# A decoder trunk on one core: the two weight forms of the gated mixer's 24 units come from a casting and an adding DMA instead of from ScalarE and VectorE

## The edit

For units 96 to 119 SyncE no longer loads raw panels. GpSimd issues, for each unit, a DMA that reads the unit's 128 weight columns from HBM and casts them to fp32r into w_hi. ScalarE then writes minus w_hi into the w_lo slot, and a second DMA of GpSimd reads the same columns from HBM again and adds them onto w_lo. VectorE's subtraction for these units is gone; TensorE waits for the adding DMA in its place. The issues stand in GpSimd's program between the sums of squares, so that the adding transfer of unit t-1 is issued behind the casting one of unit t.

```diff
+        hi_cast, HI_CAST0 = ada0_in[4:8], 32
+        lo_sum, LO_SUM0 = ada0_in[0:4], (48, 48, 64, 64)
+        RAW_SKIP = 16 * (T_FF1 - T_C) // 4
...
             load_ff(0, T_FF0 // 2)
-            for part, col in ((0, D), (4, 0)):
-                with sp.Fori(0, 2) as i:
-                    two_panels(T_C // 2 + part + 2 * i, panel["in_c"], col + 512 * i)
-            with sp.Fori(0, 2) as i:
-                two_panels(T_OUTC // 2 + 2 * i, panel["out_c"], 512 * i)
             load_ff(1, T_FF1 // 2)
...
+            def unit_weights(t):
+
+                if t < T_OUTC:
+                    c0 = (D + 128 * (t - T_C)) % (2 * D)
+                    return panel["in_c"][:, :, c0:c0 + 128]
+                return panel["out_c"][:, :, 128 * (t - T_OUTC):128 * (t - T_OUTC) + 128]
+
+            def cast_hi(t):
+
+                if t < T_FF1:
+                    pool.wait_ge(unit_done, UD0 + t - 3)
+                    pool.dma_start(w_hi[:, t % 4, :, :], unit_weights(t)).then_inc(hi_cast[t % 4], 16)
+                if t > T_C:
+                    pool.wait_ge(hi_done, t)
+                    pool.dma_start(w_lo[:, (t - 1) % 4, :, :], unit_weights(t - 1), accum_op=ALU.add).then_inc(lo_sum[(t - 1) % 4], 16)
+
             for m in range(1, 7):
+                if m >= 4:
+                    cast_hi(T_C + m - 4)
                 add_squares(norm[2], m)
+            for t in range(T_C + 3, T_C + 12):
+                cast_hi(t)
             pool.wait_ge(v_dve, 5)
             pool.dma_start(out["cv_sample"][0].rearrange("b t n -> (b t) n"), vns[:, :]).then_inc(out_done, 16)
+            for t in range(T_C + 12, T_C + 21):
+                cast_hi(t)
             for m in range(1, 7):
+                if m < 5:
+                    cast_hi(T_OUTC + 4 + m)
                 add_squares(norm[3], m)
...
             def split_hi(u):
 
                 q, s = u
-                act.wait_ge(raw_in[(s // 2) % 2], 16 * q + 16)
+                if isinstance(q, int) and T_C <= 4 * q + s < T_FF1:
+                    act.wait_ge(hi_cast[s], HI_CAST0 + 16 * (q - T_C // 4 + 1))
+                    A(w_lo[:, s, :, :], w_hi[:, s, :, :].bitcast(f32), ACT.Copy, scale=-1.0).then_inc(hi_done, 1)
+                    return
...
             def split_lo(u):
                 q, s = u
+                if isinstance(q, int) and T_C <= 4 * q + s < T_FF1:
+                    if 4 * q + s == T_C:
+                        dve.sem_inc(lo_done, T_FF1 - T_C)
+                    return
                 dve.wait_ge(hi_done, 4 * q + s + 1)
...
             def unit(q, s, rhs, wait_k=None, slot=None, korder=range(KC), rows=0):
 
                 t = 4 * q + s
-                pe.wait_ge(lo_done, t + 1)
+                if isinstance(q, int) and T_C <= t < T_FF1:
+                    pe.wait_ge(lo_sum[s], LO_SUM0[s] + 16 * (q - T_C // 4 + 1))
+                else:
+                    pe.wait_ge(lo_done, t + 1)
```

More of the change, by code:

```diff
@@ L684, in _ @@
             A = nc.scalar.activation
+            act_layer = [0]
             def split_hi(u):
                 q, s = u
-                act.wait_ge(raw_in[(s // 2) % 2], 16 * q + 16)
+                if isinstance(q, int) and T_C <= 4 * q + s < T_FF1:
+                    act.wait_ge(hi_cast[s], HI_CAST0 + 16 * (q - T_C // 4 + 1))
+                    A(w_lo[:, s, :, :], w_hi[:, s, :, :].bitcast(f32), ACT.Copy, scale=-1.0).then_inc(hi_done, 1)
+                    return
+                skipped = RAW_SKIP if not isinstance(q, int) and act_layer[0] or isinstance(q, int) and 4 * q + s >= T_FF1 else 0
+                act.wait_ge(raw_in[(s // 2) % 2], 16 * q + 16 - skipped)
                 if not (isinstance(q, int) and 4 * q + s < 4):
@@ L726, in form_hi @@
                 if k in W_RAW:
-                    act.wait_ge(raw_in[p % 2], 16 * (p // 2 + 1))
+                    act.wait_ge(raw_in[p % 2], 16 * (p // 2 + 1) - (RAW_SKIP if B >= 2 else 0))
                     src = w_quarter(raw, p, *W_RAW[k])
@@ L1182, in _ @@
             norm_rstd(norm[3])
+            act_layer[0] = 1
             ff(1, T_FF1)
@@ L1645, in weight_sum @@
                 if k == 0:
-                    dve.wait_ge(raw_in[p % 2], 16 * (p // 2 + 1))
+                    dve.wait_ge(raw_in[p % 2], 16 * (p // 2 + 1) - (RAW_SKIP if B >= 2 else 0))
                 if n and k < 3:
```

## What the kernel has to compute

```
def trunk(x, c, paged, ...):
    for layer in range(DEPTH):                       # DEPTH = 2
        sh1, sc1, g1, sh2, sc2, g2 = ada_terms(c, w_ada[layer], b_ada[layer])
        h = modulate(rms_norm(x, norm_g[layer, 0]), sh1, sc1)
        if layer % 2 == 0:      # attention and short convolution
            ...
        else:                   # mixer C, the gated one
            mix, v_rows = chunk_gmlp(h, w_in_c[j], g_v[j], w_s[j], b_s[j], w_out_c[j])
        x = x + g1[:, None, :] * mix
        h = modulate(rms_norm(x, norm_g[layer, 1]), sh2, sc2)
        x = x + g2[:, None, :] * (jnp.square(jax.nn.relu(h @ w_ff1[layer])) @ w_ff2[layer])

def chunk_gmlp(h, w_in, g_v, w_s, b_s, w_out):
    u, v = jnp.split(h @ w_in, 2, axis=-1)           # w_in 1024 x 2048
    v = rms_norm(v, g_v)
    ...                                              # s: causal mix of v within chunks of 128 tokens
    return (u * s.reshape(B, T, C_WIDTH)) @ w_out, v # w_out 1024 x 1024
```

## The kernel as it stood

| | |
|---|---|
| median of 3 runs | 1335.43 us (1334.72 to 1336.03) |
| profiled execution, span | 1336.9 us |
| PE busy | 1308.7 us (98%) |
| DVE busy | 785.6 us (59%) |
| ACT busy | 534.8 us (40%) |
| POOL busy | 193.3 us (14%) |
| granted PE clock | 9 tenths or more in all 40 slices |
| chain that ended last | PE 89%, DVE 4%, DMA 2%, issue 2%, ACT 1%, POOL 1% |

### Profiler output for the unedited kernel

The page is one execution under the profiler, slowest core; times in us unless marked ns, Lnnn a source line. Parts: engine busy times, 40 slices in busy tenths (PEclk is TensorE's granted clock), DMA queues, the critical chain, the costliest instruction groups (busy, mean ns, idle before and its releaser), DMA issues.

```text
span 1336.9 us, 26135 instructions
## 1 busy us (share of the span) xinstructions
PE 1308.7 (98%) x10430; PEld 1220.3 (91%) x10430; DVE 785.6 (59%) x1511; ACT 534.8 (40%) x968; POOL 193.3 (14%) x270
## 2 busy tenths in 40 slices
PE   8999999999999999999999999999999999999997
PEld 6789877788898998998999999999999999999997
DVE  3534432676554646956954653667556488697465
ACT  3433431555333524534533331324344354454354
POOL 4200063881310200000000210002101000000000
PEclk9999999999999999999999999999999999999999
DMA  9977788214664446354252332213223313314232
GB/s 334 380 235 256 244 267 276 96 64 168 212 221 158 158 158 197 119 189 158 95 172 66 95 95 64 68 64 95 95 64 111 95 63 100 120 65 127 88 133 99
DMA packets 128833, 195.97 MB, mean 147 GB/s; under 512 B 5884, under 2 KB 104713, under 8 KB 125652
## 3 DMA queue, kind: packets, MB, share of 16 engines
q1 hardware_dynamic: 112004, 122.83, 28.4%
q0 software_dynamic: 16720, 71.64, 15.2%
HBM read 189.82 MB, written 4.62 MB: 145 GB/s over the span
## 4 chain that ended last, share of the span: by engine, by line
PE 89%; DVE 4%; DMA 2%; issue 2%; ACT 1%; POOL 1%; SPq 0%; POOLq 0%; DVEq 0%; ACTq 0%
PE gemm L2012 62%; PE gemm L2470 11%; PE gemm L2441 3%; PE aux_ps L2047 2%; PE gemm L2168 2%; DMA raw_panels<-in_w_in_ab 1%; PE stat_ps L2180 1%; PE aux_ps L2216 1%; PE stat_ps L2358 1%; ACT P L1021 1%; PE stat_ps L2116 1%; DVE w_lo L1637 1%; DMA ada_w<-in_w_ada 1%; PE aux_ps L2097 1%; DMA v_third<-in_cache_v 1%
## 5 line engine op out<-in xcount | busy, mean ns | idle before, releaser
L2012 PE MATMUL gemm<-h_split,w_hi 128*128 128x272 f32 (+1 forms) x3328 | 569.7, 293 | 3.8 <-DVE w_lo L1194 1.8
L2012 PEld LDWEIGHTS gemm<-h_split,w_hi 128*128 128x128 f32 x3328 | 470.7, 189 | 42.9 <-issue 37.0
L2012 PE MATMUL gemm<-h_split,w_lo 128*128 128x272 f32 (+1 forms) x1664 | 346.4, 289 | 0.0
L2012 PEld LDWEIGHTS gemm<-h_split,w_lo 128*128 128x128 f32 x1664 | 263.0, 188 | 0.0
L1194 DVE TENSOR_TENSOR w_lo<-raw_panels,w_hi 128x1024 fp32r<-128x1024 f32 x160 | 195.0, 1222 | 110.2 <-ACT w_hi L692 109.0
L692 ACT ACTIVATE w_hi<-raw_panels 128x1024 fp32r<-128x1024 f32 x160 | 167.6, 1052 | 177.4 <-PE gemm L2012 145.7
L2012 PE MATMUL gemm<-hid_split,w_hi 128*128 128x272 f32 x1024 | 170.6, 288 | 0.0
L2012 PEld LDWEIGHTS gemm<-hid_split,w_hi 128*128 128x128 f32 x1024 | 144.7, 188 | 0.0
L2012 PE MATMUL gemm<-hid_split,w_lo 128*128 128x272 f32 x512 | 105.8, 288 | 0.0
L2470 PE MATMUL gemm<-hid_t,w_hi 128*128 128x272 f32 x512 | 97.9, 288 | 0.5 <-DVE c_sum L1736 0.4
L2470 PEld LDWEIGHTS gemm<-hid_t,w_hi 128*128 128x128 f32 x512 | 80.1, 188 | 1.2 <-issue 1.2
(11 more groups left out here) (356 smaller groups left out, 1837.7 us busy)
## 6 DMA issues: line engine op xcount, KB each, us to landing
raw_panels<-in_w_ff SPq DMA_DIRECT2D x68, 1024.0 KB, 5.4
ada_w<-in_w_ada POOLq DMA_DIRECT2D x36, 1024.0 KB, 5.4
kv_ring<-in_cache_k SPq DMA_DIRECT2D x64, 256.0 KB, 3.5
raw_panels<-in_w_in_ab SPq DMA_DIRECT2D x12, 1024.0 KB, 12.2
kv_ring<-in_cache_v POOLq DMA_DIRECT2D x36, 256.0 KB, 4.4
raw_panels<-in_w_in_c SPq DMA_DIRECT2D x8, 1024.0 KB, 5.5
v_third<-in_cache_v POOLq DMA_DIRECT2D x28, 256.0 KB, 5.3
ada_first<-in_w_ada POOLq DMA_DIRECT2D x8, 512.0 KB, 12.3
```

The lines of the kernel that those rows point to most:

```text
L2012: ins = mm(G[slot][:, 512 - T0W * (1 - half):512 + (T0W + rows) * half], w[:, s, k, :], rhs(k, part, T0W * half, T0W + rows * half), start ...
```

## Expected

The prediction took TensorE to bound the stage, at 6.03 us a unit. It summed +6 (first residual stretch), +4 (second) and -1 (VectorE's relief) to +9 us: 1344.5 us, range 1338 to 1358, slower 0.82.

## Timing with the edit

Change in run time: +0.4%.

The changed kernel takes 1341.27 us (median of 5 runs, 1339.19 to 1342.82) against 1335.43 us (5 runs, 1334.46 to 1336.38). The ratio is 1.004, with a 95% interval of 1.0026 to 1.0054: slower by 0.4%, or 5.8 us.

The account below looks back on a forecast made before the run.

Parts of the forecast that it names:

- The ring: In both residual stretches: cast 4.9, ScalarE's copy 1.06, square 0.64, GpSimd's sum 2.12, next cast; 8.7 us a unit against 6.03.
- The first stretch: Units before the first statistics: late casts delay the seventh square and last residual; statistics end near 791, TensorE loses about 6 us.
- The second stretch: Around units 117 to 119: late residual sums make unit 118 wait 3 to 4 us for its PSUM bank; +4 us.
- VectorE's relief: 24 subtractions of 1.22 us that VectorE loses lie off the path; at most 1 us gained.
- The rival that would have cost far more: Units 96 to 119: adding transfers of over 12 us would stall every unit; no chance of its own given.
- The way to no slowdown: Casts landing in about 2 us bring the loop under a unit's length: 1334.5 us; same 0.13, faster 0.05 overall.

## Looking back

### Why the prediction was right, and which terms were off

**The main cause.** The kernel became 5.8 us slower because ScalarE, which works in program order, stands until a casting transfer lands (4.8 us) in the two stretches where each unit also carries a residual sum, and the residual's square and rounded copy stand behind that wait. With ScalarE taking the square and the rounded copy ahead of that wait, and every transfer left in place, the two stretches took 42.03 and 60.25 us, as before the change (42.03 and 60.26), and the kernel 1336.81 us against 1337.07 for the kernel before on that chip (ratio 0.9992 to 1.0034).

**The ring.** The prediction had each cast stand behind the sum that waits for the cast before, and added up cast 4.9, copy 1.06, square 0.64 and sum 2.12 to 8.7 us a unit against 6.03. The trace shows 7.9 and 8.1 us between casts. The cast was right (4.86, 5.11, 4.75 us); the term that was mis-sized is GpSimd's sum, 1.33 to 1.37 us in these turns instead of 2.12. The 2.12 was an average over a kernel in which VectorE's subtraction, which the change removes, stood in the sum's way. That the turn closes through GpSimd, whose next cast stands behind the sum, is shown for the second stretch: with each cast issued one sum earlier and ScalarE's order left alone, it took 60.35 us.

**The first stretch.** About 6 us were forecast and 4.24 came, by the path that was forecast: the square of the seventh of eight chunks late, the last residual sum behind it, the last square, the statistics. TensorE waited 2.2 us for the sum; then the last four of its eight statistics matmuls had to wait for the last square, which ended at 784.70. At full clock those four would have ended near 785.6 (an estimate: they took 0.92 us before), which is 3.4 of the 4.24 us. The other 0.8 is the clock: after the wait the granted clock was 0.61 and 0.54 over two stretches of 2 us, so for most of them the lower of TensorE's two levels (1.2 GHz, not 2.4), and the statistics ended at 786.46. The Trainium skill (TensorE: Matmul & The Clock Gate, Part 1) names these two levels; the trace agrees in that 0.5 is the lowest that it shows. So the prediction made the wait too long, by the sum in two turns and by a last residual that came 2.8 us behind the seventh square instead of 4, and left the clock out; that the two errors partly cancel is luck.

**The second stretch.** 3 to 4 us were forecast and 2.09 came. The way was the one forecast, residual sums that hold back the PSUM bank of a unit (TensorE waited 1.5 us for VectorE's sum ahead of unit 118). But a share of it is the adding transfers', which the prediction put at nothing: without any of them 0.8 us of the loss stayed, since the three casts on the chain took 13.65 us in place of 14.96. The weight loads of unit 118 also waited 1.7 us for an adding transfer, at the same time as TensorE for VectorE's sum.

**VectorE's relief.** Up to 1 us was allowed for the 24 subtractions that VectorE lost, and nothing came: the part between the two stretches took 105.54 us before and 105.55 after. That work lay wholly beside TensorE's.

**The rival that would have cost far more**, adding transfers too slow for their unit, did not come about outside unit 118: they landed in 7.4 to 8.0 us (medians) where about 12 were free. Leaving them out altogether gave a kernel 0.74% slower than before (0.57 to 0.91%), so they are not the main cause.

**The way to no slowdown**, casts that land in about 2 us, did not come about either: they took 4.7 to 4.8 us (medians). By the fit for one transfer that the Trainium skill gives (DMA: Bandwidth & Descriptors, Anatomy of one DMA: 2.0 us and bytes at 436 GB/s) 512 KB would take an estimated 3.2 us. By that estimate a turn of the ring would have taken about 6.2 us. The traces show 4.8 for the cast and 7.4 for the adding one, and go before it.

**What stays open.** With each cast issued one sum earlier, the second stretch lost nothing (60.35 us) but the first still took 46.39, with one cast that took 7.6 us and a subtraction of VectorE behind it that took 2.78 instead of 1.45. Two raw panels landed beside that cast; that they delayed it is argued, not shown. So for the first stretch the return through GpSimd is read from the chain of waits and not shown by a run of its own.

### What to carry to other kernels

Work moved to a transfer leaves a wait in some engine's program order: look at what comes behind that wait, and whether it leads back to the next transfer. A loop of cast, copy, square and sum that takes 7.9 us beside units of 6.0 us falls behind by 1.9 us in each turn, and swapping two steps in ScalarE's order removed all of the loss that the trace shows. When TensorE waits, look for a second wait that the first one hides: here the one for the last square lay behind matmuls at the lower clock. Work taken from an engine that is not the limit (29 us of VectorE here) gave no time at all.

### What the runs showed of the hardware

A sum on GpSimd and a two-input operation of VectorE on SBUF do not run together. In the kernel before, VectorE's subtraction, the sum and VectorE's next subtraction (VectorE's timeline, then GpSimd's):

```profile
757.18 1.22 DVE L1194 TENSOR_TENSOR w_lo<-raw_panels,w_hi 128x1024 fp32r<-128x1024 f32 x1
758.31 1.89 DVE L1291 TENSOR_TENSOR h_split<-uu,h_split 128x544 fp32r<-128x544 f32 x1
```

```profile
757.36 2.25 POOL L506 TENSOR_TENSOR ssq<-ssq,sq 128x544 f32<-128x544 f32 x1 [3.78 <-ACT sq L851]
```

The sum began at 757.36 and took 2.25 us; counted from 758.31, when VectorE's next operation begins, it is 1.30, about what it takes in the turns of the kernel after, where no subtraction is running when it begins (1.33 to 1.37). VectorE's second operation took 1.89 us where the last one of the stretch, with no sum beside it, took 0.73. This agrees with what the Trainium skill (SBUF — State Buffer, Who interferes with whom) states: a VectorE instruction with two SBUF inputs and a GpSimd one that reads SBUF take turns.

The adding transfers fill the DMA engines out of proportion to their bytes. The DMA share adds up the time that packets took, as a share of 16 engines; packets overlap, so it can pass 1. From 800 to 830 us (from:to, length, busy of PE, PEld, DVE, ACT, POOL, granted clock, DMA share, GB/s) the kernel before:

```profile
800.00:830.00 30.00, 30.00 (x236) 30.00 (x236) 12.61 (x25) 5.33 (x5) 0.00 (x0) 1.00 0.27 88
```

with casts and no adding transfers:

```profile
800.00:830.00 30.00, 30.00 (x236) 30.00 (x236) 7.43 (x20) 5.30 (x5) 4.39 (x5) 1.00 0.46 86
```

and with both:

```profile
800.00:830.00 30.00, 30.00 (x236) 30.00 (x235) 7.12 (x20) 5.30 (x5) 12.38 (x10) 1.00 1.18 174
```

The casts move what the raw panels moved, and the share goes from 0.27 to 0.46; the adding transfers double the bytes and bring it to 1.18. It cost no time here: the part between the two residual stretches, where these 30 us lie, took 105.54 us before and 105.55 after.
